# Two transformer blocks in one kernel: stages hand over 128 tokens at a time, and the gate and up products are regrouped

## What was changed

Every stage hands over 128 tokens at a time. The residual banks of the first half are finished ahead of those of the second; that half is normalized, transposed and split while TensorE still works on the second, and the next stage's first chunks start on the first half, token-major (tokens on the output's partitions). The input's two parts lie side by side in `x_parts`, and from the second step on a gate or up tile takes one matmul of `w_hi` with 512 columns (both parts) and one of `w_lo` with 256, in place of three with 256; the two halves of the result are then added by a copy on ScalarE and an add on VectorE. The first step's `hidden` is token-major and is transposed on TensorE. The 16 one-column sums of the modulation stand between matmuls of the last down products. The gains of the residual stream move from GpSimd to VectorE, the gate row's bias is added ahead of the sum, and the first loads are reordered, with a first half chunk split by itself and 24 small matmuls ahead.

```diff
+            def split_projection(t, j, pair, ks=range(KT)):
...
+                for k in ks:
+                    for n in range(2):
+                        cols = slice(n * P, (n + 1) * P)
+                        nc.tensor.matmul(pair[:, n, :], wh[:, k, cols], x_parts[:, k, :, :].rearrange("p a n -> p (a n)"),
+                                         start=k == 0, stop=False, skip_group_check=True)
+                        last = nc.tensor.matmul(pair[:, n, 0:S], wl[:, k, cols], x_hi[:, k, :], start=False,
+                                                stop=k == KT - 1, skip_group_check=True)
...
-                projection(t, j, B[0], x_hi, x_lo, before=input_tile(n_in))
-                projection(t, j + 1, B[1], x_hi, x_lo)
-                gate_up(t, j + 2, 1)
-                ffn_down(t, j + 4, FT * f, first=True)
+                token_half(t, j, B[0], n_in, 0)
+                token_half(t, j + 1, B[2], n_in, 0)
+                transposes(n_in, 1)
+                token_half(t, j, B[0], n_in, 1)
+                token_half(t, j + 1, B[2], n_in, 1)
+                pe.wait_ge(silu_done, FT * f + 1)
+                split_projection(t, j + 2, GATE)
+                turn_hidden(f)
...
+                split_projection(t, j + 3, UP)
+                down(t, j + 4, FT * f, start=True)
...
+                residual_banks(before_last, (0, 1), hid_hi, hid_lo, 0)
                 if with_ada:
                     sum_gates(f)
...
+                residual_banks(last, (0,), hid_hi2, hid_lo2, 0, stop=True).then_inc(res_bank, 1)
+                residual_banks(last, (1,), hid_hi2, hid_lo2, 0, stop=True).then_inc(res_bank, 1)
                 if with_ada:
-                    sum_shifts(f)
+                    pe.wait_ge(up_ready, (FT - 1) * (f + 1))
+                    residual_product(before_last, 2, 0, hid_hi, hid_lo, 0, sums=range(0, 3))
...
+                if n_out in (2, 6):
+                    transposes(n_out, 0)
+                residual_banks(last, (3,), hid_hi2, hid_lo2, 0, stop=True).then_inc(chunk_done, 1)
...
+                def gate_summed(n):
+                    dve.wait_ge(gate_rest_kept, n - f)
+                    rest = gate_rest.rearrange("p (a n) -> p a n", a=2)
+                    nc.vector.tensor_tensor(rest, GATE[:, :, 0:S], rest, ALU.add).then_inc(gate_ready, 1)
...
                 def step(t, j, n, i):
+                    gate_summed(n)
                     split(t, j + 3)
-                    after_up(t, j, n)
+                    if with_ada:
+                        ada_half(i, range(0, KT // 2))
+                    after_up(n)
                     split(t, j + 4)
                     dve.wait_ge(chunk_done, 3 * t + (j + 3))
                     hidden_lo(n)
                     split(t, j + 5)
                     if with_ada:
-                        ada_tile(i)
+                        ada_half(i, range(KT // 2, KT))
...
-                layer_residual(2 * l + 1, LAYER_CHUNKS * l + O0 + 4)
-                layer_scaled(2 * l + 1)
-                input_split(2 * l + 1)
+                n, chunks = 2 * l + 1, LAYER_CHUNKS * l + O0 + 4
+                layer_residual(n, 0, chunks)
+                layer_residual(n, 1, chunks)
+                layer_scaled(n, 0)
+                layer_residual(n, 2, chunks)
+                input_low(n, 0)
                 split(t, 13)
+                layer_residual(n, 3, chunks)
+                layer_scaled(n, 1)
+                input_low(n, 1)
                 split(t, 14)
-                ffn(t, G0, l, True)
+                ffn(t, G0, l, True, meanwhile=lambda: layer_rows(n))
```

More of the change, by code:

```diff
@@ L288, in back, with half_of, tokens, rows_of @@
             return n if n < 2 * DEPTH else n - 1
+        def half_of(n, m):
+            return 2 * n + m if n not in (4, 5) else 4 + n + 2 * m
+        def tokens(m):
+            return slice(m * P, (m + 1) * P)
+        def rows_of(buffer, m, piece):
+            return buffer[:, piece[0]:piece[1], tokens(m)]
+        def tiles_of(flat):
+            return flat.rearrange("p (k n) -> p k n", n=P)
+        PIECES = ((0, 2), (2, 4), (4, 8))
+        def pairs(n, m, k):
+            return 8 * back(n) + 4 * m + k // 2 + 1
         def landed(t, j):
@@ new lines, in token_half @@
+            def token_half(t, j, bank, n_in, m):
+                if m == 0:
+                    pe.wait_ge(lo_ready, 3 * t + (j + 1))
+                wh, wl = chunk(w_hi, j % SLOTS, KT), chunk(w_lo, j % SLOTS, KT)
+                for k in range(KT):
+                    input_tile(n_in, k, m)
+                    last = passes(bank[:, m * S:(m + 1) * S], wh[:, k, :], wl[:, k, :], x_hi[:, k, tokens(m)],
+                                  x_lo[:, k, tokens(m)], True, m == 0 and k == 0, k == KT - 1)
+                if m == 1:
+                    last.then_inc(chunk_done, 1)
@@ new lines, in token_rows @@
+            def token_rows(t, j, bank, c, n_in, m):
+                if m == 0:
+                    if n_in == 0 and c == 0:
+                        pe.wait_ge(first_half_lo, 1)
+                    else:
+                        pe.wait_ge(lo_ready, 3 * t + (j + 1))
+                wh, wl = chunk(w_hi, j % SLOTS, 4), chunk(w_lo, j % SLOTS, 4)
+                for i in range(4):
+                    k = 4 * c + i
+                    input_tile(n_in, k, m)
+                    if m == 0 and n_in == 0 and k == 2:
+                        pe.wait_ge(lo_ready, 1)
+                    last = passes(bank[:, :], wh[:, i, :], wl[:, i, :], x_hi[:, k, tokens(m)], x_lo[:, k, tokens(m)],
+                                  True, k == 0, k == KT - 1)
+                if m == 1:
+                    last.then_inc(chunk_done, 1)
@@ L453, in token_projection, with residual_product @@
                 last.then_inc(chunk_done, 1)
-            def to_residual(t, j, xh, xl, tiles, first, last_chunk, before=lambda k: None, rows=range(2)):
-                pe.wait_ge(lo_ready, 3 * t + (j + 1))
+            def residual_product(j, b, tile, xh, xl, k, start=False, stop=False, sums=()):
                 wh, wl = chunk(w_hi, j % SLOTS, 2), chunk(w_lo, j % SLOTS, 2)
[L461 to L468, removed]
-                    for i in range(2):
[L470 to L480, removed]
-                    last.then_inc(chunk_done, 1)
@@ L483, in input_tile @@
[L483 to L509, removed]
[L510 to L515 removed]
+                m, cols = b // 2, slice(b % 2 * HALF, (b % 2 + 1) * HALF)
@@ new lines, in residual_product @@
+                h_part, l_part, wide, narrow = xh[:, k, tokens(m)], xl[:, k, tokens(m)], wh[:, tile, cols], wl[:, tile, cols]
+                for i, (stationary, moving) in enumerate(((h_part, wide), (h_part, narrow), (l_part, wide))):
+                    if i < len(sums):
+                        shift_sum(sums[i])
+                    last = nc.tensor.matmul(RES[b][:, :], stationary, moving, start=start and i == 0,
+                                            stop=stop and i == 2, skip_group_check=True)
@@ new lines, in residual_product, with residual_banks, input_tile, transposes @@
+                return last
+            def residual_banks(j, banks, xh, xl, first_tile, start=False, stop=False):
+                for b in banks:
+                    for i in range(2):
+                        last = residual_product(j, b, i, xh, xl, first_tile + i, start and i == 0, stop and i == 1)
+                return last
+            def input_tile(n, k, m):
+                pe.wait_ge(x_ready, pairs(n, m, k))
+            def transposes(n, m):
+                for c in range(2):
+                    b = 2 * m + c
+                    pe.wait_ge(z_ready, 4 * back(n) + b + 1)
+                    for k in range(4):
+                        last = nc.tensor.transpose(XT[b][:, k * P:(k + 1) * P],
+                                                   z[:, m, (4 * c + k) * P:(4 * c + k + 1) * P], ident)
+                    last.then_inc(transposed, 1)
@@ new lines, in ffn, with gate_up, down @@
+            def ffn(t, j, f, n_in, n_out, with_ada):
+                def gate_up(t, j, i):
+                    pe.wait_ge(gate_ready, (FT - 1) * f + i - 1)
+                    split_projection(t, j, GATE)
+                    pe.wait_ge(up_ready, (FT - 1) * f + i - 1)
+                    split_projection(t, j + 1, UP)
+                def down(t, j, step, start=False):
+                    pe.wait_ge(hid_ready, step + 1)
+                    pe.wait_ge(lo_ready, 3 * t + (j + 1))
+                    for i in range(2):
+                        for b in range(4):
+                            last = residual_product(j, b, i, hid_hi, hid_lo, i, start and i == 0)
+                    last.then_inc(chunk_done, 1)
+                token_half(t, j, B[0], n_in, 0)
+                token_half(t, j + 1, B[2], n_in, 0)
+                transposes(n_in, 1)
+                token_half(t, j, B[0], n_in, 1)
[3 more added lines that the diff above has]
```

(127 more changed lines are left out.)

562 lines of the change are left out of this document (332 added, 230 removed).

## What the kernel has to compute

```python
h = layer_norm(x, ln_in_g, ln_in_b)
for l in range(2):
    mix = concat(diff_attention(h @ w_in[l]), fourier_mix(...)) @ w_o[l]
    h = layer_norm(ALPHA * h + mix, ln1_g[l], ln1_b[l])
    h = layer_norm(ALPHA * h + swiglu(h, w_gu[l], w_down[l]), ln2_g[l], ln2_b[l])
mod = (silu(c) @ w_ada + b_ada).reshape(3, 3, 1024)      # shift, scale, gate of 3 sublayers
u = rmsnorm(h, norm1_g) * (1 + mod[0, 1]) + mod[0, 0]
h = h + 0.5 * mod[0, 2] * swiglu(u, ffn1_w_gu, ffn1_w_down)
u = rmsnorm(h, norm2_g) * (1 + mod[1, 1]) + mod[1, 0]
h = h + mod[1, 2] * mixer(u, ...)
u = rmsnorm(h, norm3_g) * (1 + mod[2, 1]) + mod[2, 0]
h = h + 0.5 * mod[2, 2] * swiglu(u, ffn2_w_gu, ffn2_w_down)
return rmsnorm(h, final_g)

def swiglu(u, w_gu, w_down):
    gate, up = split(u @ w_gu, 2)
    return (silu(gate) * up) @ w_down
```

## Baseline

| what | value |
|---|---|
| time, median of 3 | 1230.15 us (1229.38 to 1230.41) |
| the profiled execution, its own time | 1230.18 us |
| its span | 1228.5 us |
| TensorE (PE) busy | 1174.2 us, 96% |
| VectorE (DVE) busy | 812.7 us, 66% |
| ScalarE (ACT) busy | 559.5 us, 46% |
| share of the chain that ended last: PE, DVE, ACT | 79%, 10%, 5% |
| PE waiting for `z` ahead of transposes (L1152 and L1178) | 17.9 and 10.8 us |
| 98 to 124 us (into the first feed-forward) | PE busy 22.97 us, DVE 18.09 us |
| 300 to 322 us (into the second layer) | PE busy 19.50 us, DVE 16.42 us |
| 1002 to 1038 us (into the last feed-forward) | PE busy 32.07 us, DVE 26.78 us |
| 1216 to 1229 us (the end) | PE busy 4.48 us, DVE 8.70 us |

### Its profile

How to read it: one execution, slowest core, us unless ns; L and a number is a source line. 1 busy time by engine, 2 the same in 40 slices (tenths; PEclk the granted TensorE clock), 3 DMA queues, 4 the chain that set the end, 5 groups by cost and what they waited for, 6 DMA issues and landing times.

```text
span 1228.5 us, 20207 instructions
## 1 busy us (share of the span) xinstructions
PE 1174.2 (96%) x8020; PEld 1077.2 (88%) x8020; DVE 812.7 (66%) x1040; ACT 559.5 (46%) x650; POOL 115.0 (9%) x99
## 2 busy tenths in 40 slices
PE   5999999999899999999969999999999998999997
PEld 4887999999787799999969999988989997999996
DVE  6486867777857586777785677766467477444444
ACT  4483543343457354334344434335695435433432
POOL 3300700000330070000010000000000000000000
PEclk8999999999999999999979999998999999999999
DMA  9612477775361257777535666754424543555540
GB/s 365 225 69 103 174 266 296 275 288 206 124 220 70 103 182 266 287 278 293 201 134 213 242 254 265 291 191 161 168 82 149 194 154 149 201 182 176 199 171 35
DMA packets 34852, 242.68 MB, mean 198 GB/s; under 512 B 3793, under 2 KB 5217, under 8 KB 8177
## 3 DMA queue, kind: packets, MB, share of 16 engines
q1 hardware_dynamic: 27792, 196.03, 43.1%
q0 software_dynamic: 5520, 45.17, 10.0%
q10 hardware_dynamic: 1488, 0.76, 0.2%
HBM read 240.90 MB, written 1.05 MB: 197 GB/s over the span
## 4 chain that ended last, share of the span: by engine, by line
PE 79%; DVE 10%; ACT 5%; issue 4%; DMA 1%; SPq 0%; POOL 0%; DVEq 0%; ACTq 0%
PE bank L418 74%; ACT w_hi L802 2%; DVE x_lo L1187 1%; PE bank L493 1%; DVE w_lo L1114 1%; DVE work L1230 1%; PE bank L581 1%; DVE small L1130 1%; DMA raw<-stream 1%; DVE h L1143 1%; DVE x_hi L1185 1%; DVE h L1163 1%; DVE z L1159 1%; PE bank L558 1%; PE bank L571 1%
## 5 line engine op out<-in xcount | busy, mean ns | idle before, releaser
L1114 DVE TENSOR_TENSOR w_lo<-raw,w_hi 128x2048 fp32r<-128x2048 f32 x184 | 431.9, 2354 | 225.8 <-ACT w_hi L802 225.7
L418 PE MATMUL bank<-x_hi,w_hi 128*128 128x256 f32 x1824 | 519.5, 285 | 4.7 <-DVE w_lo L1114 2.3
L418 PE MATMUL bank<-x_lo,w_hi 128*128 128x256 f32 x1824 | 516.1, 283 | 0.0
L418 PE MATMUL bank<-x_hi,w_lo 128*128 128x256 f32 x1824 | 516.0, 283 | 0.0
L802 ACT ACTIVATE w_hi<-raw 128x2048 fp32r<-128x2048 f32 x184 | 350.8, 1908 | 181.3 <-PE bank L418 175.9
L418 PEld LDWEIGHTS bank<-x_hi,w_hi 128*128 128x128 f32 x1824 | 349.7, 192 | 11.2 <-issue 4.8
L418 PEld LDWEIGHTS bank<-x_lo,w_hi 128*128 128x128 f32 x1824 | 349.9, 192 | 1.8
L418 PEld LDWEIGHTS bank<-x_hi,w_lo 128*128 128x128 f32 x1824 | 349.9, 192 | 0.0
L418 PE MATMUL bank<-w_hi,hid_hi 128*128 128x512 f32 x352 | 139.3, 396 | 2.1 <-DVE hid_lo L1218 2.1
L418 PE MATMUL bank<-w_lo,hid_hi 128*128 128x512 f32 x352 | 139.0, 395 | 0.0
L418 PE MATMUL bank<-w_hi,hid_lo 128*128 128x512 f32 x352 | 139.0, 395 | 0.0
(11 more groups left out here) (162 smaller groups left out, 1124.7 us busy)
## 6 DMA issues: line engine op xcount, KB each, us to landing
raw<-stream SPq DMA_DIRECT2D x184, 1024.0 KB, 4.8
work<-ada POOLq DMA_DIRECT2D x24, 1536.0 KB, 7.6
gain_rows<-rows POOLq DMA_DIRECT2D x11, 512.0 KB, 6.4
gate_rows<-rows POOLq DMA_DIRECT2D x3, 512.0 KB, 10.9
h<-x SPq DMA_DIRECT2D x4, 256.0 KB, 5.0
out<-z SPq DMA_DIRECT2D x4, 256.0 KB, 2.1
c<-consts SPq DMA_DIRECT2D x1, 962.0 KB, 13.0
wf<-w_f ACTq DMA_DIRECT2D x2, 256.0 KB, 12.6
```

The source lines that it names most:

```text
L418: last = nc.tensor.matmul(out, stationary, moving, start=start and i == 0, stop=stop and i == 2, skip_group_check=True)
L1114: nc.vector.tensor_tensor(w_lo[j % SLOTS][:, :], raw[j % SLOTS][:, :], w_hi[j % SLOTS][:, :].bitcast(F32), ALU.subtract).then_inc(lo_ready, 1)
```

## Timing with the edit

Run time went up by 6.4%.

| what | before | after |
|---|---|---|
| time, median | 1229.89 us (1229.38 to 1230.41, 4 runs) | 1307.83 us (1305.90 to 1313.14, 4 runs) |
| ratio to before, 95% interval | | 1.0641 [1.0606, 1.0675] |
| the profiled execution, its own time, and its span | 1230.18, 1228.5 us | 1313.14, 1311.4 us |
| mean granted clock of TensorE, of full speed | 0.981 | 0.962 |

The change costs 78 us, where 54 us less was predicted. The profile is of the slowest of the four executions. The page after: busy time by engine, the chain that ended last by engine, and the DMA issues of the modulation's weights.

What follows compares the result with a forecast made beforehand. TensorE was taken to set the time inside the feed-forwards and to wait for VectorE at stage boundaries. The sum was 1230 - 9.6 - 41 - 9 + 6, about 1176 us, range 1155 to 1200 us.

Steps and rivals of the forecast that it cites:

- The regrouped matmuls save 9.6 us: Gate and up tiles in feed-forward steps: 0.36 us falls to about 0.3525 us, 7.5 ns for 16 tiles in 80 chunks.
- VectorE's waits for the high parts are slack that new work fills: Feed-forward steps: most of VectorE's 225.7 us of waits for the weights' high parts were expected to absorb its added work.
- the way to slower: Modulation steps: if high-part waits stay, 19.7 us a step, 24 steps add 67 us, 1243 us; chance of slower 0.07.
- The boundaries save 41 us: Stage boundaries: 10 us at the 27 us one, 7 at each of three LayerNorm boundaries, 5 at each of two around the last mixer.
- a lump of 6 us for several small costs: About 6 us given back by gains on VectorE, the transposed first hidden and waits for the gates' sums.
- The start saves 6 us, the end 3 us: Kernel's start, 17 us with 3.26 us of TensorE, was to give some 6 us; its end 3 us.

## Looking back

### Why the prediction was wrong

The forecast was 1176 us, 54 us less than before; the kernel took 1307.8 us, 78 us more. The main cause is that VectorE waits, in nearly every step with modulation, for the modulation's next weights. The change moved four of the eight products with them from the end of a step to a place ahead of the gated product. The weights have one buffer, which can be reloaded only after the eighth product, and the load takes about 7 us. With all eight products moved back to the end of the step, and nothing else, the kernel took 1266.0 us in place of 1307.8: 41.8 us. With the order as changed and seven of eight loads left out it took 1257.2 us. The waits are 105.6 us in the trace, 21 of about 5 us; the 21 steps that hold them grew by less. With 17.11 us before, three of them took about 21.5 us and the others 18.57 to 20.23, together 55.6 us more than with the products moved back. And moving the products back gives some of it away again: it lengthens the last step of each feed-forward with modulation by 5.1 us (22.08 against 16.98). From its first gated product (`silu(gate) * up`) to its last, such a feed-forward took 170 us before, 182 to 185 us after the change, and 169 to 170 us with the products moved back. The rest of the loss lies at the boundaries between stages.

Point by point, with what each step of the prediction said:

- **The regrouped matmuls save 9.6 us.** Right. The steps of the feed-forward without modulation went from 17.11 to 16.88 us, by 0.23 us, and 32 tiles of 7.5 ns make 0.24. With the products moved back the steps with modulation have 16.88 us too, but for the first and the last ones.
- **VectorE's waits for the high parts are slack that new work fills.** Half right: they fell from 225.7 to 115.5 us. But the forecast named these waits as the way to slower, priced it at 1243 us, and charged nothing for what the four moved products themselves wait for. It added busy times (14.6 us in a step of 16.9) and found room; the ring of load, products and the work between them takes 19 us (19.1 us from one issue of the load to the next), although there is room. This is the step that failed most. That the priced way had 19.7 us a step, close to what was measured, is chance: the waits that it counted halved, and the wait for the load, which it left out, came in their place.
- **The boundaries save 41 us, since one half's chain runs under the other's matmuls.** Wrong in sign. From the start to the first gated product, and from the last one of each feed-forward to the first of the next, the changed kernel takes 146.7, 148.6, 48.5 and 234.3 us, the kernel before 137.3, 136.4, 37.7 and 221.8 us: 44.8 us more. Part of it is the order of the hand-over. Handing both halves over together again was faster, by 13.0 us, and by 11.1 us with the products moved back as well. VectorE and ScalarE serve both halves in one order. At the entry to the first feed-forward the second half's last residual add came behind the first half's low parts and the split of a whole weight chunk, and that half was normalized at 132.4 us, with the halves together at 125.6 us, in the kernel before at 120.5 us. The first gated product came at 146.7, 145.2 and 137.3 us. The first half was normalized at 120.7 us, 5 us earlier than with the halves together, but the first gated product needs both halves.
- **Nothing was charged for the ends of the modulated feed-forwards** beyond a lump of 6 us for several small costs. Two costs lay there. The 16 one-column sums, put among the last down products, take 0.22 us each on TensorE ahead of the last residual banks, where before they ran behind the last down product: moving them back gave 6.8 us. And the products of the last-but-one chunk for the second half's banks were held back until the last hidden had come, so that work which could have filled TensorE's wait stood behind it: doing them ahead gave 11.8 us.
- **The start saves 6 us, the end 3 us.** The first residual add came at 116.8 us in place of 114.3, so the start with the first mixer lost 2.5 us; why was not tried. The end, from the last gated product on, went from 19.2 to 17.8 us: 1.4 us saved.

In sum, one after the other: 41.8 us the place of the products, 11.1 us the order of the hand-over, 6.8 us the sums, 11.8 us the held-back products, 71.5 of 78 us. The kernel with all four undone took 1236.3 us, still 6.8 us over the kernel before on the same chip, although it keeps the regrouped matmuls. By the profiled executions it lies in the three stretches that hold a mixer: the first gated product comes at 144.1 us in place of 137.3, and the stretches into the second and the last feed-forward are 2.8 and 4.1 us longer, while the rest of the kernel is 8.0 us shorter. What it is made of was not tried: ScalarE scales the inputs in pieces of 128 columns and rounds them too (some 4.5 us for one half, where it scaled both in 4.0 us and VectorE rounded), the first gate and up chunks are token-major with a transpose behind, the gains run on VectorE, and the start is longer.

### What to carry to other kernels

Before work is moved ahead in a loop, follow the buffers that it reads: with a single buffer, reloaded after the last use, the time from the last use of one round to the first use of the next must hold the load, and in an engine that works in order a wait there holds up all that stands behind it. Splitting a stage in two did not help here, because the second half's last step fell behind the first half's new work in VectorE's order; look at when the second half is done. In a wait for a late operand put the work that is ready ahead of it, and small matmuls that only a later stage needs behind the products that end this one.

### What was not expected of the hardware

Short gaps on TensorE cost clock as well. In the changed kernel it had no instruction from 237 to 239 us, in a step whose modulation weights had come late (VectorE's wait for them ended at 233.5). The columns are the stretch, its length, busy time and count of TensorE, of its weight loads, of VectorE, ScalarE and GpSimd, TensorE's granted clock, the DMA share and GB/s:

```profile
237.00:238.00 1.00, 0.00 (x0) 0.00 (x0) 1.00 (x2) 0.62 (x2) 0.00 (x0) 1.00 0.00 0
238.00:239.00 1.00, 0.00 (x0) 0.00 (x0) 1.00 (x1) 1.00 (x2) 0.00 (x0) 1.00 0.00 0
...
241.00:242.00 1.00, 1.00 (x5) 0.90 (x4) 1.00 (x1) 1.00 (x1) 0.00 (x0) 0.50 0.64 197
...
243.00:244.00 1.00, 1.00 (x8) 0.86 (x7) 0.96 (x2) 0.00 (x0) 0.00 (x0) 1.00 1.01 410
```

Behind the gap the granted clock was 0.50, 1.2 of 2.4 GHz, with 5 matmuls in a microsecond in place of 8. Over the kernel the mean in the profiled execution went from 0.981 to 0.962, and back to 0.980 with all four parts undone. A float32 matmul of one column (two instructions in the trace) among matmuls of 512 took 0.22 us, almost as much as one of the 512-column products (0.23 us).
